# The last group's gate weights from the ring, its final adds on VectorE, its stores from SyncE

### What does this kernel compute?

```python
h   = rmsnorm(x, g_pre_mix);  q, k, v, u = split(h @ w_in)
mix = concat(rmsnorm(attn), rmsnorm(pooled)) @ w_out
x   = x + rmsnorm(mix, g_post_mix)
ff  = square(relu(rmsnorm(x, g_pre_mlp) @ w_up)) @ w_down
x   = x + rmsnorm(ff, g_post_mlp)
gate = sigmoid(x @ w_ple_gate + b_ple_gate)      # 1024 x 1024 weights
x   = x + gate * (pe @ w_ple)                    # pe has 256 columns
```

### What was edited?

The last group's two gate blocks are taken out of the list of blocks, and its gate pieces read the blocks of the fifth group where they lie. Its final adds are done by VectorE directly behind the product, counted by a semaphore of their own, `s_yl`, and its stores are issued by SyncE, counted by `d_yl`. ORDER is the same.

```diff
     blocks = [(k, g, b // 4) for k, g, b in ORDER
-              if k in ("out", "up", "down", "gate") and b % 4 == 0]
+              if k in ("out", "up", "down", "gate") and b % 4 == 0 and (k, g) != ("gate", NG - 1)]
...
-    d_y = signal("d_y", [(g, c) for g in range(NG) for c in range(0, 8, 2)], 16)
+    d_y = signal("d_y", [(g, c) for g in range(NG - 1) for c in range(0, 8, 2)], 16)
+    d_yl = signal("d_yl", list(range(0, 8, 2)), 16)
...
+    def y_of(g):
+        return s_yl if g == NG - 1 else s_y
...
                 elif kind == "gate":                       # TensorE
-                    buf = ring_wait(("gate", g, i // 4))
+                    buf = ring_wait(("gate", min(g, NG - 2), i // 4))
...
                     if n >= 2:                             # ScalarE, ahead of Tanh
-                        e.wait_ge(s_y.sem, s_y.at[pieces("tn")[n - 2]])
+                        e.wait_ge(y_of(tn_list[n - 2][0]).sem, y_of(tn_list[n - 2][0]).at[tn_list[n - 2]])
...
                                            op1=ALU.mult).then_inc(s_mul.sem, 1)     # VectorE
+                    if g == NG - 1:
+                        e.wait_ge(s_mul.sem, s_mul.at[g, i])
+                        e.wait_ge(s_x3b.sem, s_x3b.at[g, i])
+                        v = v8(ff_of(g), M)[:, i, :]
+                        e.tensor_tensor(out=v, in0=v, in1=t, op=ALU.add).then_inc(s_yl.sem, 1)
...
-                elif kind == "tn":                         # GpSimd: add and store
+                elif kind == "tn" and g < NG - 1:
...
+                elif (kind, g) == ("tn", NG - 1) and i % 2:     # SyncE
+                    M = NC[g]
+                    e.wait_ge(s_yl.sem, s_yl.at[g, i])
+                    e.dma_start(out=y[:, XOFF[g] + (i - 1) * M:XOFF[g] + (i + 1) * M],
+                                in_=ff_of(g)[:, (i - 1) * M:(i + 1) * M]).then_inc(d_yl.sem, 16)
...
             e.wait_ge(d_y.sem, d_y.last)
+            e.wait_ge(d_yl.sem, d_yl.last)
```

More of the change, by code:

```diff
@@ L428, in build_nc @@
     blocks = [(k, g, b // 4) for k, g, b in ORDER
-              if k in ("out", "up", "down", "gate") and b % 4 == 0]
+              if k in ("out", "up", "down", "gate") and b % 4 == 0 and (k, g) != ("gate", NG - 1)]
+    assert blocks[-2:] == [("gate", NG - 2, 0), ("gate", NG - 2, 1)]
     place, before = [], []
@@ L527, in build_nc @@
     s_mul = signal("mul", pieces("tn"))
-    s_y = signal("y", pieces("tn"))
+    s_y = signal("y", [ev for ev in pieces("tn") if ev[0] < NG - 1])
+    tn_list = pieces("tn")
+    s_yl = signal("yl", [ev for ev in pieces("tn") if ev[0] == NG - 1])
     LAST0 = (0, len(steps(0)) - 1)
```

### What did one profiled run look like?

One profiled execution on the slowest core, in us unless ns is written; L12 is line 12 of the kernel. 1 busy time (PEld: TensorE's weight loads), 2 busy tenths in 40 slices (PEclk: granted clock), 3 DMA queues, 4 the chain that ended last, 5 costly groups with the idle time before them and its releaser, 6 DMA issues.

```text
span 919.6 us, 17323 instructions; the slowest of 8 cores (912.1 to 919.6 us)
## 1 busy us (share of the span) xinstructions
PE 803.4 (87%) x5136; PEld 470.9 (51%) x5136; DVE 439.3 (48%) x900; ACT 407.7 (44%) x851; POOL 395.8 (43%) x464
## 2 busy tenths in 40 slices
PE   1655946799787999999899999899999999999985
PEld 0231522356344555655456555456655556668853
DVE  3783795479441154763453593325753334113121
ACT  3146435553543355245555255654354634224342
POOL 4035476156514846024684233654332813210554
PEclk9875886999989999999999999999999999999997
DMA  8999596699878577514586514585435475568993
GB/s 150 179 220 233 132 158 92 189 167 233 217 224 208 219 236 257 204 47 149 184 275 226 184 47 144 185 267 216 160 101 206 172 230 203 207 204 300 288 222 155
DMA packets 28329, 176.79 MB, mean 192 GB/s; under 512 B 4528, under 2 KB 5808, under 8 KB 9904
## 3 DMA queue, kind: packets, MB, share of 16 engines
q1 hardware_dynamic: 20656, 139.63, 44.3%
q0 software_dynamic: 7296, 35.98, 22.5%
q10 hardware_dynamic: 288, 0.08, 0.1%
HBM read 176.00 MB, written 32.90 MB: 227 GB/s over the span
## 4 chain that ended last, share of the span: by engine, by line
PE 74%; DVE 7%; DMA 5%; issue 5%; ACT 4%; POOL 4%; DVEq 0%; POOLq 0%; ACTq 0%; SPq 0%
PE ps L849 25%; PE ps L834 24%; PE ps L814 5%; PE ps L656 3%; PE ps L860 3%; PE ps L670 3%; PE ps L625 3%; POOL accP L615 2%; DMA ring<-scr_gate 2%; PE ps L726 2%; DMA xH<-xin 2%; PE ps L753 1%; DMA ring<-scr_dn 1%; PE ps L776 1%; DVE rt L1233 1%
## 5 line engine op out<-in xcount | busy, mean ns | idle before, releaser
L849 PE MATMUL ps<-h1T,ring 128*128 128x384 bf16 (+1 forms) x1536 | 247.7, 320 | 1.0 <-DMA ring<-scr_dn 1.0
L834 PE MATMUL ps<-rot,ring 128*128 128x384 bf16 (+1 forms) x1440 | 223.0, 316 | 0.2
L849 PEld LDWEIGHTS ps<-h1T,ring 128*128 128x128 bf16 x1536 | 148.8, 98 | 97.0 <-issue 16.7
L834 PEld LDWEIGHTS ps<-rot,ring 128*128 128x128 bf16 x1440 | 140.6, 98 | 81.5 <-issue 2.4
L1341 DVE TENSOR_TENSOR h1T<-hr 128x384 bf16<-128x384 bf16 (+1 forms) x192 | 84.4, 452 | 161.5 <-ACT hr L1035 160.8
L1035 ACT ACTIVATE hr<-ps 128x384 bf16<-128x384 f32 (+1 forms) x192 | 89.8, 472 | 110.6 <-PE ps L834 76.1
L615 POOL TENSOR_TENSOR accP<-accP,sq 128x384 f32<-128x384 f32 (+1 forms) x102 | 99.5, 976 | 66.8 <-ACT sq L888 53.6
L615 POOL TENSOR_TENSOR accB<-accB,sq 128x384 f32<-128x384 f32 (+1 forms) x42 | 41.2, 981 | 196.2 <-ACT sq L888 194.8
L860 PE MATMUL ps<-rot,ring 128*128 128x384 bf16 (+1 forms) x384 | 70.3, 325 | 5.9 <-DMA ring<-scr_gate 2.1
L1429 POOL TENSOR_TENSOR xbuf<-xbuf,mixb 128x384 f32<-128x384 f32 (+1 forms) x48 | 46.6, 1004 | 47.4 <-DVE mixb L1321 47.4
L1352 DVE SCALAR_TENSOR_TENSOR th<-th,ps 128x384 f32<-128x384 f32 (+1 forms) x48 | 25.6, 532 | 80.3 <-ACT th L1065 80.2
(11 more groups left out here) (184 smaller groups left out, 987.7 us busy)
## 6 DMA issues: line engine op xcount, KB each, us to landing
ring<-scr_dn SPq DMA_DIRECT2D x42, 1024.0 KB, 5.1
ring<-scr_up SPq DMA_DIRECT2D x40, 1024.0 KB, 5.3
ring<-scr_gate SPq DMA_DIRECT2D x12, 1024.0 KB, 5.2
ring<-scr_out SPq DMA_DIRECT2D x9, 1024.0 KB, 4.9
y<-ff POOLq DMA_DIRECT2D x20, 384.0 KB, 5.0
xbuf<-xin SPq DMA_DIRECT2D x4, 1536.0 KB, 9.3
ring<-w_down POOLq DMA_DIRECT2D x6, 1024.0 KB, 11.9
scr_dn<-ring SPq DMA_DIRECT2D x6, 1024.0 KB, 6.0
```

The costliest lines, as they stand in the source:

```text
L834: last = e.matmul(ps[:, mlp_bank((kind, g, i)), 0:M], lhsT=buf[:, k * 512 + (i % 4) * 128:k * 512 + (i % 4) * 128 + 128], rhs=rot_of(g, M) ...
L849: last = e.matmul(ps[:, bank, 0:M], lhsT=buf[:, k * 128:(k + 1) * 128], rhs=h1T[:, k, 0:M], start=(k == 0), stop=(k == 31))
```

### How long did it take before?

| | before |
|---|---|
| median of the runs | 921.03 us |
| the profiled execution | 921.17 us |
| its span on the slowest core | 919.6 us (cores 912.1 to 919.6) |
| mean granted clock by core | 0.942 to 0.949 |
| PE busy | 803.4 us (87%) |
| DVE, ACT, POOL busy | 439.3, 407.7, 395.8 us |
| share of PE in the chain that ended last | 74% |
| HBM read, written | 176.00, 32.90 MB |

### What happened to the run time?

Run time went down by 0.66%.

The changed kernel took 913.33 us (median of four runs, 912.68 to 935.56) beside 920.17 us for the kernel before (four runs). The ratio is 0.9934, with a 95% interval of 0.9915 to 0.9952 (executions in which the cores of one die were slowed at a lower granted clock are left out of every ratio here, and where every execution of a chip was such a one, the cores of the other die are compared): faster by 0.66%, about 6.1 us, with 4.4 to 7.8 us inside the interval.

The account below looks back on a forecast made before the run. The prediction took the kernel to be bound by TensorE and then by what follows it. Savings of 1.9 + 2.3 + 0.8 + 1.0 = 6.0 us of 921.0 gave 915.0 us, range 911.5 to 918.5 us.

Parts of the forecast that it names:

- The earlier start: Sixth group's first gate product on TensorE: without the weight fetch it starts near 897.5 instead of 899.40, 1.9 us saved.
- The eight pairs of a gate and an embedding product on TensorE: Sixth group on TensorE: with adds on VectorE the pairs take 9.2 us instead of 11.5, 2.3 us saved.
- From TensorE's end to the last store's issue: Behind TensorE: Tanh, product, add on VectorE and SyncE issue take about 1.8 us instead of 2.6, 0.8 us saved.
- From that issue to the end: Last store's landing, 6.1 us before: may win 1 us through no 0.56 us descriptor preparation and no competing fetches.
- The prediction's way to a slower kernel: SyncE's queue: last stores wait behind long cache copies and land some 8 us late, giving 923 us; no separate chance.

Follow-up runs that it names:

- the reuse alone: The kernel before with only the sixth group's gate blocks reused, adds and stores staying on GpSimd: 925.47 us beside 925.33 us, ratio 0.9988.

### Why was the prediction right in its total and wrong in two of its terms?

The forecast was 915.0 us, 6.0 us saved out of four terms; measured were 913.33 us and, by the ratio 0.9934, 6.1 us. The slowest cores of the two profiles differ by 7.4 us (919.6 to 912.2), and this can be split into the same terms. The total came out close by luck, because one term was too large and another far too small. The main cause of the gain is that GpSimd's closing DRAIN, 5.88 us long, no longer ends the program. A DRAIN is the last instruction of each engine's list, and the program ends when all engines are past theirs. With GpSimd's late work gone, 4.7 of the 7.4 us are saved behind TensorE's last product; about 3.3 us of them are the time by which the drain had outlasted the last landing (an estimate from the two closing stretches), the rest a shorter way to the last store's issue and a quicker landing.

- **The earlier start, said to be 1.9 us: 1.79 us on the slowest core.** The sixth group's first gate product had waited 2.11 us for its weights and started at 899.40; now it waits 0.35 us for a VectorE product and starts at 897.61, as the prediction read it. But only three of eight cores had waited for the block at all. With the fetch put back into the changed kernel 1.1 us came back (ratio 0.9946 beside 0.9934), and the reuse alone gave a ratio of 0.9988 (0.9972 to 1.0004); neither is clear of noise. The term was read from the slowest core, where it is true, and is not what every core gains.

- **The eight pairs of a gate and an embedding product on TensorE, said to fall from 11.5 to 9.2 us: they took 10.55 us, 0.95 us saved and not 2.3.** The failed step is that adds on VectorE let TensorE run at 1.09 us a pair. That spacing stood between two neighbours only (905.87 to 906.96); the other starts of the group lay 1.20 to 2.14 us apart. The products go in turn to three PSUM banks, and a gate product needs the bank of the embedding product two pieces back, which comes free when VectorE has finished that piece. The loop is readable after the change: a gate product starts at 903.13, Tanh at 904.32, VectorE's product runs from 904.96 to 905.38, and the gate product two pieces on starts at 905.53. That is 2.40 us for two pieces, 1.20 us each, with no work of GpSimd in it. The first turn of the loop was longer still, 3.12 us (897.61 to 900.73): its gate product took 1.25 us, and VectorE's product began 0.54 us behind the Tanh (899.62 to 900.16) where 0.17 us is usual. Why is open; the kernel before shows nearly the same gap, 0.53 us, with GpSimd idle. The move of the adds shortened the eight pairs by 0.36 us: they took 10.91 us with the adds on GpSimd and no wait for weights, 10.55 us with them on VectorE. The other 0.59 us came from TensorE's clock behind the wait. It was 0.50 of full speed, 1.2 GHz, from 901 to 903 us in the slowest core of the kernel before, and 1.00, 2.4 GHz, after the change. That it is the clock and not the wait as such shows with the fetch put back into the changed kernel: two cores whose clock fell to 0.50 behind waits of 1.60 and 1.66 us needed 11.65 and 11.42 us for the pairs, three whose clock stayed at 1.00 behind waits of 0.68 to 1.59 us needed 10.31 to 10.47 us.

- **From TensorE's end to the last store's issue, said to fall from 2.6 to 1.8 us: it fell to about 1.65 us** (908.16 to about 909.8), 1.0 us saved.

- **From that issue to the end, said to fall by 1.0 us, from 6.1 to 5.1: it fell to 2.4 us, 3.7 saved.** This is the main cause of the measured gain, and the prediction had it under a wrong name: it took the 6.1 us for the landing of a store. The last store had landed 2.5 us after its issue (at 916.0). The rest was GpSimd's closing DRAIN: 5.88 us long, started with its last instruction at 913.5, ended at 919.4. After the change it starts at 900.8, is over at 906.4, and the landing ends the program. The landing itself became about 0.4 us quicker (2.5 to 2.1 us), not 1 us. With the stores alone back on GpSimd, 4.1 us (1.6 to 6.6) of the gain were gone (ratio 0.9979), and the stretch behind TensorE's last product was 8.2 to 8.3 us on all eight cores, beside 4.0 to 4.1 us. With the adds alone back there and the stores still on SyncE, a drain of 5.73 us ended the program just the same, so that adds and stores had to leave together: the stretch behind TensorE shrinks by 1.6 us for the stores, by 0.5 us for the adds, and by 4.7 us for both. A GpSimd memset of 0.09 us behind the last add of the changed kernel lengthened the end by 2.9 to 3.1 us on each of the eight cores.

The sum on the slowest core: 1.8 + 0.95 + 1.0 + 3.7 = 7.4 us.

- **The prediction's way to a slower kernel, stores held up behind the long copies of cached keys and values on SyncE's queue until 923 us,** did not come about. The four stores landed 2.0 to 2.1 us after their issue (median of each core). The copies were issued at about 876 us with medians of 11.9 and 14.7 us to landing, over by about 891 us, 11 us ahead of the first of the stores.

The Trainium skill, page "DMA: Bandwidth & Descriptors", section "Specifications", gives about 1 us to the first byte for transfers issued by GpSimd and about 0.6 us for SyncE and ScalarE. The trace agrees in direction and nearly in size: the median store of the last group landed 2.3 to 2.4 us after its issue from GpSimd and 2.0 to 2.1 us from SyncE. The path itself was thus worth some 0.3 us in the traces, and 0.4 us by the page, beside the 1 us that the prediction gave the landing.

The Trainium skill, page "VectorE: DVE Perf Modes", section "The DRAIN you can't avoid", tells a pipeline flush of VectorE from the DRAINs of the runtime's preamble and postamble, about 12 ns each on all five engines. The closing DRAINs measured here carry the line of the kernel's own block, and no run here shows them to be of the second kind. On the slowest core of the kernel before they took 7 ns on SyncE, 434 to 520 ns on VectorE, ScalarE and TensorE, and 5,877 ns on GpSimd, so for them the measured durations are used.

### What carries over to other kernels?

Look at the closing DRAIN of each engine at the end of a trace, and compare its end with the landing of the last output: GpSimd's took 5.1 to 5.9 us at the end of these programs, so it should have nothing to do, neither a store nor an add, in about the last 6 us of one like them. A move of only one of its late duties brought little here (1.6 us for the stores, 0.5 us for the adds); the gain of 4.7 us came when both had gone. And the spacing of two neighbouring products is no rate: follow the buffer loop over as many pieces as there are banks before giving a stage a new duration.

### What did the runs show of the hardware?

- GpSimd's closing DRAIN took 5.86 to 5.88 us where its last instruction was the issue of the program's last store, 5.55 us where it was the issue of the fifth group's last store (the changed kernel), 5.73 us with an add and 5.08 us with a memset. Counted from the end of that instruction it was over after 5.0 us with the add, the memset and the fifth group's store, and after 5.3 us with the program's last store. With the sixth group's fetch put back into the changed kernel it was longer on seven of eight cores, up to 6.6 us on those that waited for the block, and hidden all the same. What it waits for was not tried.
- On the slowest core of the kernel before, the chain of waits puts only 0.58 us of the drain down to its line, and the list of what SyncE waited for names TensorE's queue for those last 3.6 us, whose own drain was over by 910.9. The view of the block's own line shows the engine that was late.
- TensorE's granted clock was 0.50 in stretches behind an idle of 2.11 us (the slowest core before) and of 1.60 us (core 1 with the fetch put back), and was at 1.00 again within 4 us of its fall. After the shorter idle of 0.35 us it stayed at 1.00. On the slowest core of the run with the fetch put back it stayed at full speed although that core had idled 1.59 us as well; what made the difference is open.
